# Experts unrolled by fours: tokens picked and put back by one-hot products in place of gathers and stores

## The chip, the cores and the metric

The kernel runs on one core of a Trainium2 chip. The metric is the device time of one execution in microseconds (us), the median over runs. The profile is taken by the hardware on one more execution; its span, from the first to the last instruction, is a little shorter than that execution's time.

## The reference, cut to what matters

One inference step of a two-layer decoder trunk for 320 tokens (256 of a prompt, 8 x 8 of samples), model width 1024, all in float32. Layer 0 is RMSNorm, a mixer of block-sparse attention and retention, and a mixture of experts; layer 1 is RMSNorm, a diagonal state-space model (S5) with a gated linear unit (GLU), and a mixture of experts; a final RMSNorm follows. The change concerns the two mixtures:

```python
def _hier_moe(x, w_group, b_group, w_expert, b_expert, w13, w2):
    xf = x.reshape(n * t, d)                                     # 320 tokens x 1024
    pg = softmax(xf @ w_group + b_group)                         # 4 groups
    g = argmax(pg); wg = pg[g]
    le_g = (xf @ w_expert + b_expert).reshape(n_tok, 4, 8)[g]    # 8 experts in the chosen group
    tv, ti = top_k(le_g, 2)
    we = softmax(tv) * wg                                        # two experts and two weights per token
    eid = g * 8 + ti
    ...
    hb = xf[toks] @ w13[e]                                       # w13[e]: 1024 x 1024 (gate 512, up 512)
    y = (silu(hb[:, :512]) * hb[:, 512:]) @ w2[e]                # w2[e]: 512 x 1024
    out[tok] += we * y
```

Each of the 32 experts of a layer has 6.29 MB of weights, 201 MB per layer, and is used by 20 tokens on average.

## The kernel before

A program is a chain of phases. In a phase each of the five engines (PE is TensorE, DVE VectorE, ACT ScalarE, POOL GpSimd, SP SyncE) runs its own instruction list, and semaphores order the work; a phase ends when all lists have ended (`nc.Block`). `Core.clear` is a phase of its own in which POOL sets used semaphores back to zero; before there is one, between the layers. Tokens lie in three tiles of 128, 128 and 64 rows: `h` is the residual (tokens on partitions), `xn` the normed rows, `xT` their transposes. Nearly all large loads are issued by SP, in program order on one queue.

**Start.** `norm_phase` for `n10` loads the tokens, norms and transposes them; its `ahead` issues the first four of twelve units of the projection weight (`win_ring`, L341), then the tables for rotations (L343) and, by `load_later`, those of the mixer (L602). The phase `in_proj_phases` then runs the projection (L477) with attention woven in; POOL there also writes zeros to the scratch tensor `yblk` (L389, L396).

**Expert layer.** `out_proj_phase` (layer 0) or `glu_phase` (layer 1) starts the first expert weights behind its own loads. `norm_phase` `n20` or `n21` norms the rows, stores `xn` to DRAM, and then starts the other weights (`start_rest`). `routing_phase` picks two experts per token, counts the tokens of each expert, and lays out blocks of 32 slots, one block per expert and more for an expert with over 32 tokens; `slot_tok` lists the token of each slot, `dest` the row of each token's two results in `yblk`, `experts` the expert of each block, `total` the number of blocks.

`experts_phase` is a loop over rounds of three blocks, up to `total` (`Fori` with `If`; `total` is a register). There are three buffers for w13 and three for w2 (18 MB, nine units of 2 MB). Per block:
- POOL copies the block's 32 token numbers (L1514) and issues an indirect gather of 32 rows of `xn` from DRAM (L1517).
- PE turns them (8 transposes into `xps`, L1531), DVE copies them to `xgT` (L1576).
- PE makes gate and up (L1537): 8 chunks of the 1024 inputs by 4 column strips, 32 products of 32 stationary columns on 256 moving ones, in two passes each. Four strips run beside each other.
- ACT takes the silu (L1566), DVE the product with up (L1578), PE turns the hidden rows (`hps`, L1549), DVE copies them (L1580), PE makes the down product (`yps`, L1556), DVE copies it to `y` (L1583).
- SP loads the weights of block b into the buffer of block b-3 when that is used (`ExpertWeights.load`: L1187 for the two halves of w13, L1183 for w2), and stores y of block b-3 in four DMAs of 32 KB (L1503).

PE waits for both halves of w13 at once:

```python
pe.wait_ge(w13_ready[p], 32 * i + 32)
```

**Back to the tokens.** In the next norm phase `Combination` gathers from `yblk` the two result rows of each token (six indirect gathers on POOL, L1601) and DVE adds them to `h` with their weights (six operations, L1609); ACT squares the rows (L260) after that.

## Time and profile before

| | |
|---|---|
| median of 3 runs | 1737.28 us (1736.96 to 1739.55) |
| profiled execution | 1732.96 us |
| its span | 1731.1 us |
| PE busy | 1178.1 us, 68% |
| DVE, ACT, POOL busy | 450.5, 249.8, 162.4 us |
| mean granted TensorE clock | 0.794 |
| DMA | 492.79 MB, mean 285 GB/s |
| two expert layers by the gate products' first and last start | 403.3 to 871, and 1223 to 1693 us |

Busy time is per engine and overlaps with that of the others. A share of the span is an average over stages that wait for different things, so the stages have to be read one by one. The granted clock is a fraction of 2.4 GHz; 0.5 is 1.2 GHz. "DMA share" is the busy share of the 16 DMA engines and can read a little over 1. Matmuls of float32 count as two instructions, transposes as one.

### The profile page before, as it was taken

The numbers are of one execution on the slowest core, as the hardware profiler recorded it, in microseconds if no ns is written. First come the engines' busy times: TensorE is split into PE (matmuls) and PEld (weight loads), VectorE is DVE, ScalarE is ACT, GpSimd is POOL, SyncE is SP. The second block draws the span as 40 slices with busy tenths as digits, with TensorE's granted clock in tenths as the row PEclk, the third lists the DMA queues.
The fourth block names the chain that finished last, engine by engine and source line by source line (L and its number), as shares of the span: only waits on it lengthen the run. The fifth ranks groups of instructions, "written<-read, shape, count | busy, mean of one in ns | idle before, by whom it ended". The sixth has DMA issues, their size and how long they took to land. (4 is left out here: it accounts for less than half of the span.)

```text
span 1731.1 us, 28355 instructions
## 1 busy us (share of the span) xinstructions
PE 1178.1 (68%) x10943; PEld 703.4 (41%) x10943; DVE 450.5 (26%) x1062; ACT 249.8 (14%) x383; POOL 162.4 (9%) x233
## 2 busy tenths in 40 slices
PE   5999887956766675666735357993676666666661
PEld 3555664343433333333325246533443333333331
DVE  1014554041110001010137997125110100100112
ACT  1010212011101101110114133202110110110011
POOL 1100001001000000000012900000100000000001
PEclk8999879957977777787765569895787877777776
DMA  9322354756999999999952002726699999999994
GB/s 320 122 97 74 126 167 164 316 194 241 397 418 415 412 412 416 412 407 411 427 151 59 1 1 99 270 101 242 255 403 411 413 408 411 415 412 408 413 427 138
DMA packets 88789, 492.79 MB, mean 285 GB/s; under 512 B 20508, under 2 KB 46364, under 8 KB 63484
## 3 DMA queue, kind: packets, MB, share of 16 engines
q1 hardware_dynamic: 80596, 472.56, 68.7%
q0 software_dynamic: 5696, 17.70, 3.1%
q10 hardware_dynamic: 2448, 1.87, 0.5%
q8 instruction: 32, 0.52, 0.1%
q14 instruction: 17, 0.14, 0.0%
HBM read 470.29 MB, written 21.79 MB: 284 GB/s over the span
## 5 line engine op out<-in xcount | busy, mean ns | idle before, releaser
L1537 PE MATMUL gu<-w,xgT_e 128*32 128x256 f32 x3456 | 293.8, 514 | 194.0 <-DMA w<-in_moe_w 188.1
L1537 PEld LDWEIGHTS gu<-w,xgT_e 128*32 128x32 f32 x3456 | 136.7, 146 | 331.2 <-DMA w<-in_moe_w 192.9
L1556 PE MATMUL yps<-w,hidT_e 128*32 128x256 f32 x2048 | 162.5, 473 | 24.6 <-DVE hidT_e L1580 24.6
L1578 DVE TENSOR_TENSOR hid_e<-gu,act_g_e 64x256 f32<-64x256 f32 x64 | 27.4, 428 | 559.0 <-ACT act_g_e L1566 559.0
L1566 ACT ACTIVATE act_g_e<-gu 64x256 f32<-64x256 f32 x64 | 24.0, 375 | 841.2 <-PE gu L1537 841.2
L477 PE MATMUL z_ps<-win_ring,xT 128*128 128x384 f32 x384 | 130.2, 496 | 8.2 <-PEq L224 8.2
L1549 PE MATMUL hps<-ident,hid_e 32*64 32x32 f32 x1024 | 73.2, 279 | 67.6 <-DVE hid_e L1578 67.6
L1549 PEld LDWEIGHTS hps<-ident,hid_e 32*64 32x64 f32 x1024 | 68.0, 209 | 96.5 <-issue 96.5
L1556 PEld LDWEIGHTS yps<-w,hidT_e 128*32 128x32 f32 x2048 | 71.6, 132 | 85.5 <-issue 33.6
L477 PEld LDWEIGHTS z_ps<-win_ring,xT 128*128 128x128 f32 x384 | 73.0, 194 | 58.2 <-issue 12.7
L1566 ACT ACT_TABLE_LOAD x64 | 82.1, 1283 | 39.3 <-issue 18.2
L1514 POOL COPY idx_e<-slot_tok 32x1 uint32 x64 | 11.5, 179 | 787.0 <-PE xps L1531 722.3
L1531 PEld LDWEIGHTS xps<-ident,xg_e 32*128 32x128 f32 x512 | 61.1, 198 | 44.6 <-issue 44.6
L1531 PE MATMUL xps<-ident,xg_e 32*128 32x32 f32 x512 | 68.1, 273 | 12.3 <-DMA xg_e<-scratch_xn,idx_e 12.3
L1583 DVE COPY y_e<-yps 128x256 f32<-128x256 f32 x64 | 27.2, 425 | 177.8 <-PE yps L1556 177.8
L1537 PE MATMUL gu<-wg_first,xgT_e 128*32 128x256 f32 x640 | 48.3, 468 | 21.6 <-DMA wg_first<-in_moe_w 20.4
L1517 POOL DMA_INDIRECT xg_e<-scratch_xn,idx_e x64 | 56.2, 879 | 50.9 <-POOL idx_e L1514 50.9
L1085 PE MATMUL op_acc<-wo,mixT 128*128 128x512 f32 (+1 forms) x144 | 55.1, 606 | 0.5 <-ACT mixT L1116 0.5
L1580 DVE COPY hidT_e<-hps 128x128 f32<-128x128 f32 x64 | 18.7, 292 | 85.0 <-PE hps L1549 85.0
L1537 PEld LDWEIGHTS gu<-wg_first,xgT_e 128*32 128x32 f32 x640 | 23.3, 134 | 42.9 <-DMA wg_first<-in_moe_w 21.3
L1984 PE MATMUL s_ps<-ident,s_fs 128*128 128x128 f32 x64 | 15.1, 384 | 37.0 <-DVEq L1945 37.0
L1576 DVE COPY xgT_e<-xps 128x256 f32<-128x256 f32 x64 | 27.2, 425 | 40.0 <-PE xps L1531 39.9
(362 smaller groups left out, 1231.5 us busy)
## 6 DMA issues: line engine op xcount, KB each, us to landing
w<-in_moe_w SPq DMA_DIRECT2D x172, 2048.0 KB, 36.7
wg_first<-in_moe_w SPq DMA_DIRECT2D x20, 2048.0 KB, 34.4
win_ring<-in_w_in_even SPq DMA_DIRECT2D x12, 1536.0 KB, 10.5
scratch_yblk<-y_e SPq DMA_DIRECT2D x256, 32.0 KB, 32.9
wo<-in_w_out_even SPq DMA_DIRECT2D x4, 1536.0 KB, 11.5
wg_first<-in_s_w_glu SPq DMA_DIRECT2D x2, 2048.0 KB, 10.6
wg_rest<-in_s_w_glu SPq DMA_DIRECT2D x2, 2048.0 KB, 13.6
scratch_yblk<-zero_rows POOLq DMA_DIRECT2D x8, 496.0 KB, 9.0
```

What stands on the lines that cost most here:

```text
L477: last = nc.tensor.matmul(zp[:, t, n % 2, 0:NB], k.xT[:, c, P * t:P * (t + 1)], wr[:, r, c, :], start=c == 0, stop=c == KC - 1)
L1085: last = nc.tensor.matmul(out, mixT[:, c, P * t:P * t + ROWS[t]], wo[:, c, half * 512:(half + 1) * 512], start=c == 0, stop=c == KM - 1)
L1517: nc.gpsimd.indirect_dma_start(xg[p][:], None, k.d["xn"], bass.IndirectOffsetOnAxis(ap=idx[p][:], axis=0)).then_inc(gathered[p], 16)
L1531: last = nc.tensor.transpose(xps[:, c, :], xg[p][:, c:D:KC], k.ident[0:SLOT, 0:SLOT])
L1537: last = nc.tensor.matmul(gu[p][STRIP[q], 0:WIDE], xgT[p][:, c, :], wa[p][:, c, WIDE * q:WIDE * (q + 1)], start=c == 0, stop=c == KC - 1)
L1549: last = nc.tensor.matmul(hps[64 * q:64 * q + 64, 0, j * SLOT:(j + 1) * SLOT], hid[strip, j:WIDE:4], k.ident[strip, strip], start=True, st ...
L1556: last = nc.tensor.matmul(yps[p][STRIP[q], 0:WIDE], hidT[:, j, :], wb[p][:, j, WIDE * q:WIDE * (q + 1)], start=j == 0, stop=j == 3)
L1566: nc.scalar.activation(act_g[HI, :], gu[p][0:64, 0:WIDE], ACT.Silu).then_inc(silu, 1)
L1576: nc.vector.tensor_copy(xgT[p][:], xps[:]).then_inc(x_copied, 1)
L1578: nc.vector.tensor_tensor(hid[HI, :], gu[p][HI, 0:WIDE], act_g[HI, :], ALU.mult).then_inc(hidden, 1)
L1580: nc.vector.tensor_copy(hidT[:].rearrange("p j n -> p (j n)"), hps[:, 0, :]).then_inc(h_copied, 1)
L1583: nc.vector.tensor_copy(y[p][:], yps[p][:, 0:WIDE]).then_inc(y_copied, 1)
```

## The change

- The loop over blocks becomes straight code over the 32 experts, one block of 32 slots each, whether an expert has tokens or not. `dest` is now 32 times the expert plus the slot. Blocks beyond the first of an expert (`more`) run behind all others, in a loop whose count is a register; it has up to 19 rounds of work and none where no expert has more than 32 tokens.
- The experts go by quads. For each quad DVE makes one-hot matrices of the tokens against 128 slots (`one_hots`: 6 comparisons of `lane` with the shifted `dest`, 6 sums and products, 3 combinations): `pick` (0 or 1) and `mixw` (the token's weight). `gathers` multiplies `xn`, which stays in SBUF, with `pick`: 8 chunks by 3 token tiles, 24 products of 128 moving columns, into `xps`; DVE and ACT copy one half each. This replaces the xn store, the indirect gather and the eight transposes per block.
- `back_turns` transposes `mixw` (three transposes); `combine_products` multiplies it with the quad's 128 result rows `y4`, in five outputs of 512 columns, and DVE adds these to `h` (six operations). This replaces the y stores, `yblk`, its zeros, and `Combination`.
- Gather of quad q+1 stands behind the gate product of expert 4q+1, combination of quad q-1 behind that of expert 4q, the turn of `mixw` ahead of that of expert 4q+2.
- Weights: `WeightRing`, nine units of 2 MB (w13 in two halves, then w2), each with a semaphore of its own; a unit is loaded when the one nine before it is used. PE waits for the two halves of w13 apart. The last three (layer 0) or four units (layer 1) of the first nine are issued in `ahead` of the norm, behind the router's loads; in layer 0 they take the place of the projection weight `wo`.
- `y` is copied by DVE and ACT, two strips each.
- A `k.clear()` more in each layer, ahead of `moe_layer`. The S5 phase's loads no longer wait for the gathers.
- The tables and `load_later` move from `ahead` of the first norm into the projection phase's SP list, ahead of the projection units that it loads.

The core of the diff:

```diff
@@ in_proj_phases
         def ahead(sp):
-            for r in range(RING):
+            for r in range(SLOTS_IN):
                 sp.dma_start(wr[:, r], w[:, :, r * NB:(r + 1) * NB]).then_inc(w_ready[r], 16)
-            for t, name in ((rope, "rope"), (xpos, "xpos"), (causal, "causal")):
-                sp.dma_start(t[:], k.c[name]).then_inc(tables, 16)
-            load_later(sp)
...
             @block.sync
             def _(sp):
-                for n in range(RING, BLOCKS):
+                for t, name in ((rope, "rope"), (xpos, "xpos"), (causal, "causal")):
+                    sp.dma_start(t[:], k.c[name]).then_inc(tables, 16)
+                load_later(sp)
+                for n in range(SLOTS_IN, BLOCKS):
...
-                nc.gpsimd.memset(zero[:], 0.0).then_inc(zeroed, 1)
...
-                for n in range(LOTS):
-                    pool.dma_start(lots[n], zero[0:rows // LOTS]).then_inc(cleared, 16)
@@ weights
+class WeightRing:
...
+    def load(self, sp, unit):
+        slot = unit % RING
+        sp.dma_start(self.slots[slot], self.source(unit // UNITS, unit % UNITS)).then_inc(self.k.ring_ready[self.li][slot], 16)
+
+    def wait(self, pe, unit):
+        pe.wait_ge(self.k.ring_ready[self.li][unit % RING], 16 * (unit // RING + 1))
@@ moe_layer
+                for unit in range(ahead_units, RING):
+                    ring.load(sp, unit)
...
-            norm_phase(k, f"n2{li}", k.i["norm2"][li], "pc", rows, ahead, (xn, stored), weights.start_rest)
+            norm_phase(k, f"n2{li}", k.i["norm2"][li], "pc", None, ahead, (xn, None))
@@ experts_phase, SP
+                for unit in range(RING, UNITS * NE):
+                    e, what = divmod(unit - RING, UNITS)
+                    if what == 0:
+                        sp.wait_ge(first_used, e + 1)
+                    elif what == 1:
+                        sp.wait_ge(gate_up, e + 1)
+                    else:
+                        sp.wait_ge(y_done, e + 1)
+                    ring.load(sp, unit)
@@ experts_phase, PE
+        def gathers(rows_of, n):
+            for c in range(KC):
+                for t in range(TILES):
+                    r = ROWS[t]
+                    last = nc.tensor.matmul(xps[:].rearrange("p a b -> p (a b)")[:, c * n:(c + 1) * n], xn[0:r, t, c:D:KC],
+                                            rows_of[0:r, t, 0:n], start=t == 0, stop=t == TILES - 1)
+            return last
...
+                gather(0)
+                for b in range(NE):
+                    q, i = divmod(b, QUAD)
+                    x = xgT[q % 2][:, :, SLOT * i:SLOT * (i + 1)]
...
+                    if i == 2:
+                        turn_back(q)
+                    ring.wait(pe, UNITS * b)
+                    gate_up_products(pe, x, units, gu[b % 2], 0).then_inc(first_used, 1)
+                    ring.wait(pe, UNITS * b + 1)
+                    gate_up_products(pe, x, units, gu[b % 2], 1).then_inc(gate_up, 1)
+                    if i == 0 and q:
+                        combine(q - 1)
+                    if i == 1 and q + 1 < QUADS:
+                        gather(q + 1)
+                    pe.wait_ge(hidden, b + 1)
...
+                    hidden_turns().then_inc(h_turned, 1)
+                    pe.wait_ge(h_copied, b + 1)
...
+                    ring.wait(pe, UNITS * b + 2)
+                    down_products(units[2]).then_inc(y_done, 1)
+                combine(QUADS - 1)
@@ experts_phase, DVE
+                one_hots(dsh[:, 0], P, 0)
+                dve.sem_inc(picked, 1)
+                x_copy(0)
+                for b in range(NE):
...
+                    V.tensor_tensor(hid[HI, :], gu[b % 2][HI, 0:WIDE], act_g[HI, :], ALU.mult).then_inc(hidden, 1)
+                    if i == 0 and q:
+                        add_all(q - 1)
+                    if i == 1 and q + 1 < QUADS:
+                        x_copy(q + 1)
+                    dve.wait_ge(h_turned, b + 1)
+                    V.tensor_copy(hidT[:].rearrange("p j n -> p (j n)"), hps[:, 0:P]).then_inc(h_copied, 1)
+                    dve.wait_ge(y_done, b + 1)
...
+                    own.inc(V.tensor_copy(y4[q % 2][STRIP[i], 0:WIDE], yps[STRIP[0], 0:WIDE]))
+                    V.tensor_copy(y4[q % 2][STRIP[i], WIDE:2 * WIDE], yps[STRIP[1], 0:WIDE]).then_inc(ycopied_v, 1)
+                    if i == 0 and q + 1 < QUADS:
...
+                        one_hots(dsh[:, q + 1], P, (q + 1) % 2)
+                        dve.sem_inc(picked, 1)
+                add_all(QUADS - 1)
@@ program
-            moe_layer(k, 0, rows, routes[0], weights, place)
+            out_proj_phase(k, mix, wo, early)
+            k.clear()
+            moe_layer(k, 0, routes[0], ring, place, RING - 3)
```

## Rows read from the trace of the kernel before

**Rows 1.** The page, part 2: TensorE's busy tenths in 40 slices of 43.3 us.
```profile
PE   5999887956766675666735357993676666666661
```

**Rows 2.** Windows: us, busy time (x instructions) per engine, clock, DMA share, GB/s.
```profile
core 0: us, PE busy (x) PEld busy (x) DVE busy (x) ACT busy (x) POOL busy (x), PEclk, DMA share, GB/s
...
24.00:28.00 4.00, 4.00 (x7) 2.18 (x7) 0.00 (x0) 0.00 (x0) 3.69 (x7) 0.50 1.08 365
...
865.00:870.00 5.00, 3.96 (x48) 1.99 (x52) 0.00 (x0) 0.00 (x0) 0.00 (x0) 0.66 0.88 357
...
305.00:330.00 25.00, 25.00 (x67) 8.85 (x64) 0.00 (x0) 0.00 (x0) 0.00 (x0) 1.00 1.01 430
480.00:560.00 80.00, 50.03 (x583) 27.70 (x586) 7.76 (x20) 8.29 (x10) 5.25 (x10) 0.78 1.01 416
840.00:860.00 20.00, 15.69 (x178) 8.70 (x172) 2.29 (x6) 3.32 (x4) 0.00 (x0) 0.76 1.01 427
```

**Rows 3.** Timeline of ScalarE, layer 0: start us, us, instruction [idle before, releaser].
```profile
430.36 0.38 ACT L1566 ACTIVATE act_g_e<-gu 64x256 f32<-64x256 f32 x1 [8.08 <-PE gu L1537]
440.11 0.38 ACT L1566 ACTIVATE act_g_e<-gu 64x256 f32<-64x256 f32 x1 [7.97 <-PE gu L1537]
...
491.83 0.38 ACT L1566 ACTIVATE act_g_e<-gu 64x256 f32<-64x256 f32 x1 [14.83 <-PE gu L1537]
...
871.16 0.38 ACT L1566 ACTIVATE act_g_e<-gu 64x256 f32<-64x256 f32 x1 [13.07 <-PE gu L1537]
```

**Rows 4.** Timeline of SP: the first weight loads of layer 0's loop.
```profile
407.15 2.79 SPq L1187 DMA_DIRECT2D w<-in_moe_w  x2
```

**Rows 5.** DMA issues: out<-in, queue, count, KB each, median us to landing.
```profile
w<-in_moe_w SPq DMA_DIRECT2D x172, 2048.0 KB, 36.7
...
win_ring<-in_w_in_even SPq DMA_DIRECT2D x12, 1536.0 KB, 10.5
...
xg_e<-scratch_xn,idx_e POOLq DMA_INDIRECT x64, 7.3
```

**Rows 6.** Groups by line, 860 to 1731 us: count | busy us, mean ns | idle.
```profile
L1531 PE MATMUL xps<-ident,xg_e 32*128 32x32 f32 x264 | 35.1, 273 | 6.3 <-DMA xg_e<-scratch_xn,idx_e 6.3
...
L2196 PE MATMUL glu_ps<-wg_rest,token_rows 128*128 128x512 f32 x64 | 27.7, 594 | 0.0
...
L308 PE MATMUL turned_ps_n<-ident,token_rows 128*128 128x128 f32 (+1 forms) x24 | 4.6, 369 | 11.6 <-DVE token_rows L289 11.6
...
L2230 DVE TENSOR_TENSOR glu_b<-glu_ps,bglu 128x512 f32<-128x512 f32 (+1 forms) x6 | 4.2, 692 | 0.2
```

**Rows 7.** Timeline, layer 0, from the end of routing to the first gate product.
```profile
391.99 0.17 DVE L1420 CAST dest<-destf_r 128x6 uint32<-128x6 f32 x1
...
393.14 0.65 DVE L1428 TENSOR_SCALAR ohb_r<-ohb_r,token 128x108 f32<-128x108 f32 x3
...
403.30 6.00 PE L1537 MATMUL gu<-w,xgT_e 128*32 128x256 f32 x64 [0.60 <-DVE xgT_e L1576]
```

**Rows 8.** Timeline, from layer 0's last down product into the next norm.
```profile
873.67 1.93 PE L1556 MATMUL yps<-w,hidT_e 128*32 128x256 f32 x32 [0.39 <-DVE hidT_e L1580]
...
883.61 1.28 ACT L252 ACT_TABLE_LOAD   x1 [12.08 <-PEq L180]
...
901.09 0.17 DVE L283 TENSOR_SCALAR ss_n<-ss_n 128x4 f32<-128x4 f32 x1 [1.27 <-ACT s_cs L260]
```

**Rows 9.** Timeline of the kernel's start.
```profile
3.37 9.98 SPq L341 DMA_DIRECT2D win_ring<-in_w_in_even  x4
...
15.54 0.42 DVE L294 COPY xT<-turned_ps_n 128x256 f32<-128x256 f32 x1 [0.38 <-PE turned_ps_n L308]
...
22.85 0.43 SPq L602 DMA_DIRECT2D mixer_heads<-table_heads  x1
...
23.73 23.59 PE L477 MATMUL z_ps<-win_ring,xT 128*128 128x384 f32 x64 [8.23 <-PEq L224]
```

**Rows 10.** DMA queues from 400 to 480 us: packets, MB, share of 16 engines.
```profile
q8 instruction: 3, 0.05, 0.2%
```

More of the change, by code:

```diff
@@ L196, in ps, with norm_phase @@
         return ctx.enter_context(self.nc.psum_tensor(name, shape, F32))
-def norm_phase(k, tag, gain, chunks, store, ahead=None, later=None, behind=None, gain_at=None, combine=None):
+def norm_phase(k, tag, gain, chunks, store, ahead=None, later=None, behind=None, gain_at=None):
     nc = k.nc
@@ new lines, in experts_phase @@
+        one = [sb(f"one{j}", [P, TILES, P]) for j in range(2)]
+        pick = [sb(f"pick{b}", [P, TILES, P]) for b in range(2)]
+        part = sb("part", [P, TILES, P])
+        mixw = [sb(f"mixw{b}", [P, TILES, P]) for b in range(2)]
+        back = [sb(f"back{b}", [P, NTOK]) for b in range(2)]
+        xgT = [sb(f"xgT{b}", [P, KC, P]) for b in range(2)]
+        act_g, hid = sb("act_g", [P, WIDE]), sb("hid", [P, WIDE])
+        hidT = sb("hidT", [P, 4, SLOT])
+        y4 = [place.all[:, D * b:D * (b + 1)] for b in range(2)]
@@ new lines, in experts_phase, with h_part, gate_up_products @@
+        m_added, m_own, passed = k.sem("m_added"), k.sem("m_own"), k.sem("m_passed")
+        PER_MORE = 21
+        def h_part(t, half):
+            return k.h[0:ROWS[t], t, half * 512:(half + 1) * 512]
+        def gate_up_products(pe, x, units, out, half):
+            for c in range(4 * half, 4 * half + 4):
+                for q in range(STRIPS):
+                    at = (c % 4) * D + WIDE * q
+                    last = nc.tensor.matmul(out[STRIP[q], 0:WIDE], x[:, c, :], units[half][:, at:at + WIDE],
+                                            start=c == 0, stop=c == KC - 1)
+            return last
@@ new lines, in combine_products, with more @@
+        def combine_products(m, to, of, y, n):
+            t, half = OUTS[m]
+            lhs = of[0:n, P * t:P * t + ROWS[t]]
+            if t < 2:
+                return nc.tensor.matmul(to[:], lhs, y[0:n, half * 512:(half + 1) * 512], start=True, stop=True)
+            for h in range(2):
+                last = nc.tensor.matmul(to[64 * h:64 * h + 64, :], lhs, y[0:n, h * 512:(h + 1) * 512], start=True, stop=True)
+            return last
+        def more(eng, body):
+            total = eng.value_load(route["total"][:], min_val=0, max_val=MORE)
+            with eng.Fori(0, MORE_ROUNDS) as i:
+                with eng.If(MORE_ROUND * i < total):
+                    for j in range(MORE_ROUND):
+                        with eng.If(MORE_ROUND * i + j < total):
+                            body(MORE_ROUND * i + j)
@@ L1522, in _, with load @@
+                sp.wait_ge(y_done, NE)
+                def load(b):
+                    sp.wait_ge(m_y, b + 1)
+                    e = sp.value_load(route["experts"][0:1, bass.ds(b, 1)], min_val=0, max_val=NE - 1)
+                    for what in range(UNITS):
+                        sp.dma_start(ring.slots[what], ring.source(e, what)).then_inc(m_ready, 16)
+                more(sp, load)
+                sp.sem_inc(passed, 1)
             @block.tensor
             def _(pe):
-                pe.sem_inc(x_turned, BUFS)
@@ L1562, in _, with x_copy @@
+                more(pe, extra)
             @block.scalar
             def _(act):
-                def step(i, p, b):
-                    act.wait_ge(gate_up, b + 1)
-                    nc.scalar.activation(act_g[HI, :], gu[p][0:64, 0:WIDE], ACT.Silu).then_inc(silu, 1)
-                blocks(act, step)
+                def x_copy(q):
+                    act.wait_ge(gathered, q + 1)
+                    S.copy(xgT[q % 2][:, 4:8].rearrange("p c n -> p (c n)"), xps[:, 1]).then_inc(xcopied_a, 1)
@@ new lines, in add_all @@
+                def add_all(q):
+                    for m in range(NO):
+                        n = NO * q + m
+                        dve.wait_ge(combed, n + 1)
+                        if q:
+                            dve.wait_ge(added, n)
+                        adds(cps[n % 2], m, added)
+                own.do(V.tensor_tensor(dsh[:].rearrange("p q t j -> p q (t j)"),
+                                       route["dest"][:].rearrange("p t j -> p (t j)").unsqueeze(1).broadcast_to([P, QUADS, 2 * TILES]),
+                                       route["quad"][:].unsqueeze(2).broadcast_to([P, QUADS, 2 * TILES]), ALU.subtract))
@@ L1622, in s5_layer @@
+                more(dve, step)
+def s5_layer(k, zT, gain, rows, glu, room):
     with k.phase() as sc:
@@ L2265, in program, with early @@
                 even_mixer_phase(k, z, mix, qt, tables, tables_ready)
-            weights = ExpertWeights(k, 0)
-            early = [(which, b) for b in range(2) for which in ("w13", "w2")]
-            weights.place(memory, *early)
-            out_proj_phase(k, mix, lambda sp: weights.start(sp, *early))
-            moe_layer(k, 0, rows, routes[0], weights, place)
+            slots = k.sb(memory, "ring0", [P, RING, 4096])
+            ring = WeightRing(k, 0, [slots[:, r] for r in range(RING)])
+            wo = slots[:, RING - 3:].rearrange("p r n -> p (r n)").rearrange("p (c n) -> p c n", c=KM)
+            def early(sp):
+                for unit in range(RING - 3):
+                    ring.load(sp, unit)
+            out_proj_phase(k, mix, wo, early)
+            k.clear()
+            moe_layer(k, 0, routes[0], ring, place, RING - 3)
         k.clear()
```

521 lines of the change are left out of this document (264 added, 257 removed).

## The prediction

> **What bounds the kernel now.** I read the page's slices first: TensorE's row [rows 1] stands at 5 to 7 in two long runs, slices 10 to 19 and 29 to 38, and these are the two expert layers: it is not what they wait for. The table by stretch [rows 2] tells what is: from 480 to 560 us all 16 DMA engines are busy (share 1.01) and move 416 GB/s, while TensorE is busy 50 of 80 us at a mean granted clock of 0.78. So the experts run at the pace of their weights. The timeline of ScalarE gives the pace: one silu per expert block, 24 blocks from 491.83 to 871.16 us, 15.81 us each [rows 3]. The first experts, whose weights lie loaded already, come every 9.75 us (430.36 to 440.11): that is what the engines need with TensorE warm. There are 64 silus and so 32 blocks in each layer: no expert has over 32 tokens, and the changed kernel's rounds for surplus blocks will run empty.
>
> Each layer is then a sum of three: a head (routing until the first weight buffer comes free, 407.15 us in layer 0 [rows 4]), a stream (87 units of 2 MB after the nine that lie ready), and a tail (last unit until the next norm has its sums of squares). In layer 0 the last weights land at about 869.4 us (the stretch from 865 to 870 has a share of 0.88 [rows 2]), so the stream takes 462.3 us. Layer 1 repeats this, and I use layer 0's numbers for both.
>
> **Stream.** Both kernels hold nine units, free them in the same order, and load 2,048 KB at a time [rows 5]. What leaves is the traffic beside the weights: per expert an indirect gather of 32 rows of 4 KB and four stores of 32 KB, 0.26 MB beside 6.29 MB of weights. By bytes at an unchanged 416 GB/s an expert would need 15.1 us. But the gathers cost more than bytes: from 840 to 860 us there are stores and no gathers any more (POOL idle), and the engines move 427 GB/s [rows 2]; from 305 to 330 us, with weights alone, 430. I take 430: 87 x 2.097 MB / 430 GB/s = 424.3 us. Unrolling adds instruction fetch. In the 80 us in which the loop's body of three experts is first run, the instruction queue moves 3 packets, 0.05 MB [rows 10], so one block of 16 KB per expert: 0.5 MB a layer, 1.3 us. With 0.4 us for a thin start (while TensorE frees the first units one by one) the stream takes 426.0: **36.3 us less** per layer. Bounds: 15.1 us per expert gives 440 us with the fetches and 22 less; 434 GB/s, a little above any row, 40 less.
>
> The Trainium skill (DMA: Bandwidth & Descriptors, Where 436 GB/s comes from) says that for transfers from HBM to SBUF the HBM side binds, at about 358 GB/s for one core. By that the stream would be 509.6 us and the change could not bring it under the old 462.3. The trace disagrees: 416 GB/s in mixed traffic, 430 in weights alone [rows 2], so it gets no chance below.
>
> **Does TensorE keep up?** An expert's weights now come every 14.65 us, a quad's (four experts') every 58.6. A warm expert was 9.75 us; its eight transposes (35.1 us for 264, so 1.06 [rows 6]) and the wait for their copy (0.6) go, leaving 8.1, or 32.3 a quad. Added per quad: the gather, 24 products of 128x128 on 128 columns, which as f32 run as two passes each, 48. The trace has no such product; the nearest are the norm's transposes of the same token rows, 24 in 4.6 us, 0.19 each [rows 6]. A pass of 128 columns cannot be under its weight load, so 0.19 is the low end and 9.2 us; if load and pass did not overlap at all, about 0.3 and 14.4. I take 9.5, plus 1.9 in which it waits for the one-hots (DVE starts them after the y copy), less the 1.1 of silu wait that it covers. The combination: five outputs of 512 columns, two passes each at 0.43 (GLU, 27.7 us / 64), paced by six DVE adds of 0.69 [rows 6]: 4.0 beyond what it covers. Turning the weights back: 0.6. Sum 47.2 of 58.6. Cold, the streaming part (gate, up, down and combination, some 23 us of it) doubles: 70. At the mean clock of before, 0.78, it is 24 + 23/0.78 = 53.5; the break-even clock is 0.67. A busier TensorE waits less before each expert, so I expect the clock to stay at or above 0.78. A lump of gather and combination makes TensorE up to 11 us late; a weight's landing takes 36.7 us from its issue [rows 5], so some seven units are under way and the queue does not run dry. On DVE about 15 us of work per quad, on ScalarE less: no bound.
>
> **Head.** Before, 11.3 us lay between the dest cast (391.99) and the first gate product (403.30) [rows 7]: one-hots over blocks, a product that makes the slot list, the indirect gather, its transposes. These go, and small steps ahead of the cast, 0.6 us. After it now come the copy of the expert list 0.2, a phase change 0.6, the one-hots (shifted slots, 6 comparisons, 6 sums and products, 3 combinations over 128 columns, each at 0.22 to 0.3 by the nearest row, 0.65 for three of 108 columns) 4.4, the first gather 9.5 and its copy 0.7: 15.4, less 0.6 ahead of it. So +3.5. The first half of the gate product, which frees the first unit, then runs warm: 3.85 us before (407.15 less 403.30), about 1.9 now. A new semaphore clear between projection and norm costs 0.3 (a plain phase change) to 3, an estimate from the 8 us between the last product and the next norm [rows 8], most of which are copy and stores; I take 1.3. Together **+2.8 us** per layer, from 0 to +9.
>
> The xn stores and the extra wait for them leave the queue; the norm's own work hides them. The last three or four units are now issued ahead of the norm's products, behind the router's small loads on the same queue; nothing waits for them before the experts begin.
>
> **Tail.** Before: last weights at 869.4, the last down product from 873.67 to 875.60, then y copy, stores and their landing, phase end and clear; the norm begins at 883.61, gathers y from DRAM, adds it six times, and has its sums at 901.09 [rows 8]: 31.7 us. After: the two halves of w13 are waited for apart, so the last down product ends 3.0 us after the last weights (half a gate product behind the half that landed 4.9 earlier, 2.6 of silu, turn and copies, 1.9). Then y copies 1.0, first combination product 1.0, six adds at 0.72 and gaps 4.6, empty rounds and phase end 2.5, sqrt table and three squares 5.0: 17.1. **-14.6 us** per layer; from -17 to -9 by the empty rounds, which no row shows (0.3 to 8).
>
> **Start.** The norm's block ends when SP has issued its queue. SP issues the four projection units until 13.35 and tables until 23.3 us, while DVE's last copy ends at 15.96; the first projection product starts only at 23.73 [rows 9]. The diff moves these tables into the next block. The first projection unit lands at about 14 (issued at 3.37; 10.5 us is the median of such a load [rows 5]), so products start at about 16.4: -7.3 us. The clock is then still up: before, the first 4 us ran at 0.50 and held 7 products [rows 2], against 57 in the other 19.6 us [rows 9]: -1.6. From there TensorE's slices are 9, 9, 9 and 8 [rows 1], so the gain stays. **-8.9 us**, -5 to -10. The zero rows on POOL (4 MB) go as well and hid behind TensorE.
>
> **Sum.** -8.9 + 2 x (2.8 - 36.3 - 14.6) = -105.1 us. The profiled execution took 1732.96 us (span 1731.1); it becomes 1627.9. The median of the runs, 1737.28, is 4.3 above it: **1632 us**.
>
> **Rivals.**
> (a) The rate does not rise: the stream goes on at 15.1 us per expert. For: the long stretch of the stream stays at 416 [rows 2]. Against: 427 as soon as the gathers end. 2 x 14 us dearer: 1660. Chance 0.15.
> (b) TensorE becomes the bound, in part: gather passes at 0.3 us and a clock under 0.7 make a quad 59 to 66 us. For: the clock falls to 0.5 whenever TensorE has waited. Against: warm it needs 47. 1640 to 1730, typically 1690. Chance 0.07.
> (c) The other side: unrolled code has to be fetched through full DMA engines. Transfers of a separate queue land in 7.3 us there (the gathers, median [rows 5]), and the loop, once its three blocks were there [rows 10], ran without. One block per 12 us of work is hidden if it is asked for ahead; if each made TensorE wait 7.3 us, an expert would take 11.8 + 7.3 = 19.1 us, the stream 554 and the kernel 1632 + 2 x 128 = 1888. It decides from 16.5 us per expert, where two streams of 29 experts make up the 105 us: a wait of 4.7 us per block. A TensorE that stays cold, 70 a quad or 17.5 an expert, would lie beyond it too, at 1795. Against: the three blocks that were fetched between 400 and 480 us, at full DMA, left the experts at 9.75 us. Chance of slower, by fetch or by cold clock, 0.09.
> The Trainium skill (Runtime: NRT & Kernel Launch, Instruction fetch mechanics) says that the sequencer fetches the next 16 KiB while it runs the current one, and that straight code suits this better than branches. The three blocks above agree.
>
> **Chances.** The forecast, 1614 to 1648, 0.66; (a) 0.15; (b) 0.07; slower 0.09; better than 1614, 0.03. The likeliest gives the time; up to 1678, which takes in (a) with its bounds, 8 in 10 are held: 1614 to 1678. A change under 0.2% (3.5 us) could not be told from none here, and only the seam between (b) and (c) lies there: faster 0.90, same 0.02, slower 0.08.
>
> **What would show it.** Right: silus 14.6 to 14.8 us apart in the stream at 425 to 430 GB/s and a DMA share of 1; first gate product of layer 0 some 4 us later after the end of the projection; 17 us from last weights to the sums of the next norm; the first projection product at 16 to 17 us. Wrong: a DMA share under 1 in the stream, with TensorE busy nearly all the time (b) or idle without a releaser (c); 416 GB/s or less at share 1 (a).

## The result and the profile after

The changed kernel takes 1686.28 us (median of 4 runs, 1685.71 to 1686.48), the kernel before 1737.12 beside it: a ratio of 0.9713, with 95% interval 0.9686 to 0.9739. It is faster, but by 51 us and not by the 105 forecast; 1686 lies above the range of 1614 to 1678. The profiled span went from 1731.1 to 1684.6 us, 46.5 less.

The page's 40 slices of the changed kernel answer to [rows 1]:

```profile
PE   7999887957999999899745457995699989998873
...
PEclk9999878965778877877865578896677887788886
DMA  7422554742799999999932002635289999999992
```

TensorE's digit in the expert layers (slices 9 to 19 and 29 to 38) is now 7 to 9, and in layer 0 the DMA engines reach 9 only in slice 11, two slices in. The page's costliest group is the gather:

```profile
L1434 PE MATMUL xps<-pick_e,token_rows 128*128 128x128 f32 (+1 forms) x768 | 254.7, 483 | 30.0 <-DVEq L1646 16.9
L1434 PEld LDWEIGHTS xps<-pick_e,token_rows 128*128 128x128 f32 (+1 forms) x768 | 201.7, 327 | 85.6 <-issue 42.5
```

254.7 us over 16 quads are 15.9 each, where the forecast took 9.5. Layer 0 by stretches (busy time of each engine, granted clock, DMA share, rate), beside [rows 2]:

```profile
core 0: us, PE busy (x) PEld busy (x) DVE busy (x) ACT busy (x) POOL busy (x), PEclk, DMA share, GB/s
404.00:420.00 16.00, 14.44 (x176) 7.51 (x176) 4.03 (x17) 2.43 (x5) 0.00 (x0) 0.72 0.71 287
420.00:440.00 20.00, 18.50 (x80) 14.24 (x80) 2.49 (x8) 0.96 (x2) 0.00 (x0) 0.58 0.70 297
440.00:460.00 20.00, 17.30 (x235) 9.50 (x231) 3.11 (x8) 2.64 (x7) 0.00 (x0) 0.82 0.84 339
460.00:480.00 20.00, 18.25 (x220) 10.12 (x213) 10.29 (x28) 2.22 (x6) 0.00 (x0) 1.00 1.00 424
480.00:500.00 20.00, 19.61 (x109) 13.83 (x113) 1.81 (x4) 1.74 (x4) 0.00 (x0) 0.57 1.01 431
```

Read the last two columns downwards. From 460 us the weights come at 424 to 431 GB/s with a share of 1, as forecast. Before that the share is 0.70 and 0.84: the queue has nothing to load, for 6 and 3 us. These first microseconds, in which units of the ring begin to come free, are called the ramp below. The stretches with the gather (420 to 440, 480 to 500) are also those with the low clock.

The head, on TensorE's timeline (start, duration; compare the first gate product in [rows 7]):

```profile
387.16 16.26 PE L1434 MATMUL xps<-pick_e,token_rows 128*128 128x128 f32 x48 [8.51 <-DVEq L1646]
404.20 6.35 PE L1410 MATMUL gu<-ring,xgT_e 128*32 128x256 f32 x64 [0.78 <-DVE xgT_e L1624]
...
416.44 3.68 PE L1410 MATMUL gu<-ring,xgT_e 128*32 128x256 f32 x64
```

The gather takes 16.26 us, and the first gate product is still cold: 6.35 us, where the second takes 3.68. The tail, on VectorE's timeline (compare [rows 8]):

```profile
858.20 0.69 DVE L1629 TENSOR_TENSOR h<-comb,h 128x512 f32<-128x512 f32 x1 [2.17 <-PE comb L1449]
...
863.61 0.69 DVE L1632 TENSOR_TENSOR h<-comb,h 64x512 f32<-64x512 f32 x1
864.34 0.17 DVE L1674 TENSOR_SCALAR dmore_e<-dest 128x6 f32<-128x6 f32 x1
872.83 0.06 DVE L266 MEMSET ss_n<- 128x4 f32 x1 [8.32 <-PEq L180]
877.55 0.17 DVE L272 TENSOR_SCALAR ss_n<-ss_n 128x4 f32<-128x4 f32 x1 [4.66 <-ACT s_cs L253]
```

`dmore` is the last work of the experts, and the next norm begins 8.32 us later: empty rounds, the end of the block, and the clear. The surplus loop always goes through five rounds with a test in each (20 blocks for the 19 that are possible), whatever the count is.

Stage by stage:

| stage | forecast | measured | from, before to after |
|---|---|---|---|
| start, to VectorE's last add of the output projection | -8.9 | -7.6 | ends 352.85, 345.27 |
| head, layer 0, from there to the first load | +2.8 | +8.3 | loads start 407.15, 407.90 |
| stream, layer 0, to the last weights | -36.3 | -21.8 | 462.3, 440.5 long |
| tail, layer 0, to the sums of the next norm | -14.6 | -2.5 | 31.7, 29.2 long |
| S5 and GLU, to the start of the norm ahead of the experts | 0 | -1.5 | 271.7, 270.2 long |
| layer 1, from there to the sums of the last norm | -48.1 | -21.4 | 550.6, 529.2 long |
| sum | -105.1 | -46.5 | |

### The profile page after: what moved, and what is told of

The parts are those of the page before. It is cut to its first block and busy times, and to the rows that moved or that the text cites. A ratio compares the mean times of both kernels' runs of the same rounds, so it can differ in the third digit from the quotient of the medians.

```text
span 1684.6 us, 26396 instructions
## 1 busy us (share of the span) xinstructions
PE 1376.3 (82%) x11415; PEld 853.2 (51%) x11415; DVE 559.9 (33%) x1374; ACT 233.1 (14%) x481; POOL 76.9 (5%) x88
## 3 DMA queue, kind: packets, MB, share of 16 engines
q8 instruction: 95, 1.56, 0.4%
## 5 line engine op out<-in xcount | busy, mean ns | idle before, releaser
L1434 PE MATMUL xps<-pick_e,token_rows 128*128 128x128 f32 (+1 forms) x768 | 254.7, 483 | 30.0 <-DVEq L1646 16.9
L1434 PEld LDWEIGHTS xps<-pick_e,token_rows 128*128 128x128 f32 (+1 forms) x768 | 201.7, 327 | 85.6 <-issue 42.5
L1410 PE MATMUL gu<-ring,xgT_e 128*32 128x256 f32 x3456 | 217.5, 406 | 23.8 <-DMA ring<-in_moe_w 22.2
L1410 PEld LDWEIGHTS gu<-ring,xgT_e 128*32 128x32 f32 x3456 | 117.8, 118 | 115.8 <-issue 29.0
L1426 PE MATMUL yps<-ring,hidT_e 128*32 128x256 f32 x1376 | 121.2, 512 | 21.3 <-DVE hidT_e L1659 19.4
L1663 DVE COPY token_rows<-yps 32x256 f32<-32x256 f32 x64 | 26.6, 415 | 185.7 <-PE yps L1426 185.7
L1426 PEld LDWEIGHTS yps<-ring,hidT_e 128*32 128x32 f32 x1376 | 51.5, 138 | 65.1 <-issue 27.6
L1449 PE MATMUL comb<-token_rows,back_e 128*128 128x512 f32 x128 | 66.2, 654 | 1.9 <-DVE token_rows L1664 1.9
L1061 PE MATMUL op_acc<-ring,mixT 128*128 128x512 f32 (+1 forms) x144 | 56.4, 617 | 0.5 <-ACT mixT L1092 0.5
L1587 ACT ACTIVATE act_g_e<-gu 64x256 f32<-64x256 f32 x64 | 24.1, 376 | 226.5 <-PE gu L1410 226.5
L1629 DVE TENSOR_TENSOR h<-comb,h 128x512 f32<-128x512 f32 x64 | 44.2, 691 | 20.5 <-PE comb L1449 20.5
```

Of the source, the lines that this page charges most:

```text
L1061: last = nc.tensor.matmul(out, mixT[:, c, P * t:P * t + ROWS[t]], wo[:, c, half * 512:(half + 1) * 512], start=c == 0, stop=c == KM - 1)
L1410: last = nc.tensor.matmul(out[STRIP[q], 0:WIDE], x[:, c, :], units[half][:, at:at + WIDE], start=c == 0, stop=c == KC - 1)
L1426: last = nc.tensor.matmul(yps[STRIP[q], 0:WIDE], hidT[:, j, :], w2[:, at:at + WIDE], start=j == 0, stop=j == 3)
L1434: last = nc.tensor.matmul(xps[:].rearrange("p a b -> p (a b)")[:, c * n:(c + 1) * n], xn[0:r, t, c:D:KC], rows_of[0:r, t, 0:n], start=t == ...
L1449: return nc.tensor.matmul(to[:], lhs, y[0:n, half * 512:(half + 1) * 512], start=True, stop=True)
L1587: S.activation(act_g[HI, :], gu[b % 2][0:64, 0:WIDE], ACT.Silu).then_inc(silu, 1)
```

## The experiments

The first theory after the result was this: the gather costs 15.9 us a quad because TensorE runs cold in it (0.50 inside it) and its load and pass do not overlap; that lump of work starves the queue in the ramp; and the empty rounds cost some 4 us a layer. The rivals: the strided operand loads slowly; the transfers or instruction fetch hold the stream; the gap in the tail is the end of the block. All runs below are of the changed kernel with one edit unless said otherwise; "ratio" is to the kernel before, run beside them.

**Where the gather's time goes.** The stationary operand takes other columns of `xn`, first neighbouring ones:

```diff
-  matmul(xps[...], xn[0:r, t, c:D:KC], rows_of[0:r, t, 0:n], ...)
+  matmul(xps[...], xn[0:r, t, c * P:(c + 1) * P], rows_of[0:r, t, 0:n], ...)
```

> The gather's stationary operand is 128 neighbouring columns of xn in place of every eighth column; so other inputs are picked than the reference's, and only the time is of use. My theory: a quad's gather takes 15.9 us (254.7 us of xps products / 16) because TensorE's granted clock stands at 0.50 through it and a pass's weight load and its 128 columns don't overlap, 0.33 us per pass; the step between elements plays no part. Then the first gather stays at 16.3 us and the time at 1686 (1682 to 1690). Rival: the strided operand is loaded slowly. Then the gather falls to about the 9.5 us that I had predicted, the head by 6.8 us per layer and the ramp with it, and the time is 1655 to 1675.

Measured: 1673.34 us (2 runs), ratio 0.9634 (0.960 to 0.9668). Its page:

```profile
L1434 PE MATMUL xps<-pick_e,token_rows 128*128 128x128 f32 (+1 forms) x768 | 154.5, 337 | 23.2 <-DVEq L1646 16.9
L1434 PEld LDWEIGHTS xps<-pick_e,token_rows 128*128 128x128 f32 (+1 forms) x768 | 117.9, 210 | 63.8 <-DVEq L1646 17.4
```

9.7 us a quad: the forecast's 9.5. My theory falls and the rival stands, but for the first gather of each layer, which still runs at clock 0.50 and takes 15.06 us. What the rest turns on is the load at full clock. In the changed kernel the second gather begins warm; these are its loads from 422 to 423 us, and the stretches around (columns as above):

```profile
L1434 PEld LDWEIGHTS xps<-pick_e,token_rows x4: 309/336/338, 421.7 to 422.6; 128*128 128x128 f32 x2, 64*128 64x128 f32 x2
...
422.00:423.00 1.00, 1.00 (x4) 0.81 (x4) 0.00 (x0) 0.00 (x0) 0.00 (x0) 1.00 0.92 393
423.00:424.00 1.00, 1.00 (x5) 0.95 (x4) 0.00 (x0) 0.00 (x0) 0.00 (x0) 0.67 1.00 426
424.00:425.00 1.00, 1.00 (x4) 0.63 (x3) 0.00 (x0) 0.00 (x0) 0.00 (x0) 0.50 1.11 475
```

and with neighbouring columns, from 422 us on:

```profile
L1434 PEld LDWEIGHTS xps<-pick_e,token_rows x18: 183/188/193, 421.9 to 424.9; 128*128 128x128 f32 x12, 64*128 64x128 f32 x6
...
426.00:428.00 2.00, 2.00 (x14) 1.52 (x14) 0.00 (x0) 0.00 (x0) 0.00 (x0) 1.00 1.01 434
```

At clock 1.00 a load of every eighth column takes 336 ns, one of neighbours 188 (medians). In the changed kernel the clock falls to 0.50 here some 2 us into the gather, and all fourteen later gathers end at or near 0.50; with neighbours it stays at 1.00 in thirteen of them. In the other one, the second of layer 1, it falls to 0.50 as well and the gather takes 13.53 us. Does the cost of a load grow with the distance?

```diff
+  step 2: xn[0:r, t, 256 * (c // 2) + c % 2:256 * (c // 2 + 1):2]
+  step 4: xn[0:r, t, 512 * (c // 4) + c % 4:512 * (c // 4 + 1):4]
```

> The gather's stationary operand takes every second column of xn (256 columns for two chunks); other inputs are picked than the reference's, only the time is of use. The run with neighbouring columns had 0.188 us per weight load at clock 1.0, every eighth column 0.337. My theory: the load pays for each stretch of memory that holds a single one of its values. The Trainium skill (SBUF, Door 1: The DMA port swizzle) puts such a stretch at 16 bytes and asks for two reads in each; by that a step of 2 costs nothing. Expected from the rows alone: between the two ends, 0.188 and 0.337 us; I take 0.19 to 0.21, no fall of the clock in the second gather, and 1673 (1669 to 1678). Rival: any step breaks the load: 0.30 or more, the clock falls to 0.50, and 1686.

> The same with every fourth column. My theory: each stretch then holds one value as it does with every eighth, so the load costs as much: 0.33 us, the clock falls to 0.50 in each gather, and the time is that of the changed kernel, 1686 (1681 to 1690). Rival: the cost grows with the distance, so that half the step is about half way: 0.24 to 0.28 us, and 1676 to 1681.

Step 2, then step 4, each with loads that began at full clock and the stretch around them:

```profile
L1434 PEld LDWEIGHTS xps<-pick_e,token_rows x44: 189/193/197, 472.1 to 479.9; 128*128 128x128 f32 x28, 64*128 64x128 f32 x16
...
472.00:480.00 8.00, 8.00 (x46) 6.22 (x44) 0.30 (x1) 0.00 (x0) 0.00 (x0) 1.00 1.01 427
```

```profile
L1434 PEld LDWEIGHTS xps<-pick_e,token_rows x8: 305/328/332, 415.9 to 417.9; 128*128 128x128 f32 x6, 64*128 64x128 f32 x2
...
417.00:418.00 1.00, 1.00 (x4) 0.82 (x4) 0.00 (x0) 0.00 (x0) 0.00 (x0) 1.00 0.92 393
```

Loads at clock 1.00 for steps of 1, 2, 4 and 8 (medians): 188, 193, 328, 336 ns. The means over the whole runs, 210, 216, 322 and 327, mix both levels of the clock and would not show it by themselves, since at 0.50 a load of neighbours takes 333 too. So the cost jumps between a step of 2 and of 4 floats and does not grow with the distance. The Trainium skill (SBUF — State Buffer, Door 1: The DMA port swizzle) describes lines of 16 bytes that want two reads each; these four numbers agree with that, though the same paragraph calls a step of 4 floats free, which it is not here. Weighed in the prediction, that paragraph would have been a reason to take a value near the gather's high bound. Two parts missed: with step 2 the second gather of layer 0 fell to clock 0.50 (13.66 us; the later ones 8.85, one of them 9.33), and with step 4 the time, 1676.93 us (ratio 0.9661, 0.9633 to 0.9689), lies in the rival's range; step 2 gave 1672.78 (0.9637, 0.9609 to 0.9665), so by time the two can't be told apart. The theory for step 4 stands on the loads alone. Part of its time is seen: 2.4 us are gained before the routing ends, where the edit does nothing yet, and layer 0's last silu to the next sums takes 25.0 us against 28.1, its last products being warm.

Is it the step alone, or the step together with a cold start? Three products of 512 columns, whose result nobody uses, keep TensorE at work while VectorE makes the first one-hots:

```diff
+                for n in range(3):
+                    matmul(cps[0][:], k.ident[:], k.h[:, 0, 0:512], start=True, stop=True)
                 gather(0)
```

> The changed kernel with the three products ahead of the first gather, and nothing else: the gather reads every eighth column. My theory: such a weight load takes 0.34 us at clock 1.0 as at 0.50, so the first gather stays at 16 us though it begins warm, the clock falls in it to 0.50 within some microseconds, and the first gate product is cold again: 1685 to 1689, against 18 us gained by the same three products where the columns are neighbours. Rival: the step is slow only together with the low clock; then the first gather takes 9 to 10 us and the time is 1668 to 1674.

Measured: 1688.93 us, ratio 0.9733 (0.9709 to 0.9756). Loads of the first gather, and two stretches of it:

```profile
L1434 PEld LDWEIGHTS xps<-pick_e,token_rows x11: 309/334/338, 392.0 to 394.9; 128*128 128x128 f32 x7, 64*128 64x128 f32 x4
...
392.00:393.00 1.00, 1.00 (x5) 0.88 (x4) 0.00 (x0) 0.00 (x0) 0.00 (x0) 1.00 0.00 0
395.00:400.00 5.00, 5.00 (x16) 3.89 (x17) 0.00 (x0) 0.00 (x0) 0.00 (x0) 0.52 0.00 0
```

The gather's first microsecond still runs at 0.50, but from 392 to 395 us the clock is 1.00, loads take 334 ns all the same, and from 395 to 400 it is down to 0.52. The gather takes 15.66 us. So the step alone does it; and so does the low clock alone, as the first gather with neighbours showed (333 ns a load, 15.06 us). Only neighbours at full clock give the short load. With the step, with the low clock, and with neither, a pass takes about as long as its load: 0.33, 0.31 and 0.18 us.

**What the stream lost.** The seven later gathers are left out (their quads work on the first one's tokens), or only moved:

```diff
-                    gathers(pick[q % 2], P).then_inc(gathered, 1)
+                    if q: pe.sem_inc(gathered, 1)
+                    else: gathers(pick[q % 2], P).then_inc(gathered, 1)
```

> Only the first quad's tokens are picked; the seven gathers behind it are left out (their quads work on what the first one left), so TensorE loses 7 x 15.9 us per layer. My theory: the stream lost 14 us per layer between its first issue and its steady rate, because the first units come free too slowly while TensorE is in the second gather; from then on it ran at 427 GB/s. Then DMA share is 1.0 from the first 10 us of the stream on, it takes 426 to 428 us in place of 440.5, and the time is 1686 - 2 x 13 = 1660 (1654 to 1668). Rival: what held the stream is the transfers themselves or instruction fetch, and TensorE's lumps don't matter: 1682 to 1688.

```diff
-                    if i == 1 and q + 1 < QUADS:      # PE: gather(q + 1); DVE, ACT: x_copy(q + 1)
+                    if i == 3 and q + 1 < QUADS:
```

> The gather of the next quad, and its copies, stand behind the gate product of the quad's fourth expert in place of its second; nothing else. My theory: the queue ran dry because only five units had come free (8 to 20 us into the stream) when TensorE went into the second gather for 16 us. Two experts later eleven units are free by then and last until 462 us, so the ramp loses nothing; TensorE itself needs 54.9 us per quad without its waits for DMA, so it saves at most the 8.7 us that it waited for weights: 6 to 9 us per layer, 1686 - 15 = 1671 (1667 to 1677). Rival: TensorE alone is the bound and the place of its lumps doesn't matter: 1684 to 1688.

Measured: 1667.56 us without them (ratio 0.9592, 0.9561 to 0.9622) and 1671.78 with them moved (0.9625, 0.9603 to 0.9647). The ramp of the moved one, to be read against the stretches above:

```profile
420.00:440.00 20.00, 16.56 (x223) 8.98 (x219) 6.00 (x23) 2.41 (x7) 0.00 (x0) 0.83 1.01 426
440.00:460.00 20.00, 19.87 (x120) 15.02 (x111) 1.56 (x4) 1.19 (x3) 0.00 (x0) 0.65 1.01 428
```

The share is 1.01 where it was 0.70 and 0.84, with every gather as long as before: 14.5 us came from the place alone. Taking the later gathers away altogether gave at most some 4 more (the two intervals overlap), so behind the ramp the stream is bound by its transfers, at 426 and 428 GB/s in the stretches shown. Two gathers that happened to run at 0.50 say the same: layer 0's stream is 430.3 us long with neighbours, where the second gather took 8.52 us, and 437.6 with step 2, where it took 13.66; in layer 1, where it is the other way round (13.53 and 8.85), the whole layer takes 525.6 and 516.5 us.

**What the tail lost.** One test around the loop of surplus rounds, on each engine:

```diff
+            with eng.If(total > 0):
                 with eng.Fori(0, MORE_ROUNDS) as i:
```

> One test of the count around the loop of surplus rounds, on each of the four engines that have it; nothing is left out. My theory: of the 8.3 us (layer 0, with the clear) and 5.7 us (layer 1) between DVE's last step in the experts and the next norm, 3 to 4.5 us are seven empty rounds; they go, and the time is 1686 - 8 = 1678 (1676 to 1681). Rival: these microseconds are the end of the block and the fetch of the next phase's instructions, and not the rounds: 1685 to 1687.

Measured: 1682.01 us, ratio 0.9686 (0.9663 to 0.9709). VectorE's timeline at the end of both layers:

```profile
864.17 0.17 DVE L1675 TENSOR_SCALAR dmore_e<-dest 128x6 f32<-128x6 f32 x1
869.39 0.06 DVE L266 MEMSET ss_n<- 128x4 f32 x1 [5.05 <-PEq L180]
...
1666.39 0.17 DVE L1675 TENSOR_SCALAR dmore_e<-dest 128x6 f32<-128x6 f32 x1
1668.53 0.06 DVE L266 MEMSET ss_nf<- 128x4 f32 x1 [1.97 <-PEq L1464]
```

From `dmore` to the next norm: 5.2 and 2.1 us, where it was 8.5 and 5.9. The empty rounds, five by the kernel's constants and not seven as in the expectation, cost 3.3 and 3.8 us; what is left is the block's end (2.1) and, in layer 0, 3.1 more. A clear stands there and not behind layer 1, so I put these 3.1 down to it; no run leaves it out. The rows give 7.1 us as expected, the time only 4.3, and 1682.01 lies just above the theory's range: from those sums to layer 1's, S5 and GLU took 2.6 us longer in this profile, which I can't explain.

**What the head lost.** Now the norm writes `xn` by chunk, so that the right inputs are neighbours; with the test of the run above:

```diff
-   scalar_tensor_tensor(out=xn[0:r, t, :], in0=k.h[0:r, t, :], ..., in1=g[0:r, :])
+   scalar_tensor_tensor(out=xn[0:r, t, :].rearrange("r (c p) -> r c p", c=KC),
+                        in0=k.h[0:r, t, :].rearrange("r (p c) -> r c p", c=KC), ..., in1=g[0:r, :].rearrange("r (p c) -> r c p", c=KC))
```

> The norm ahead of the experts writes xn by chunk (input 8p + c at column 128c + p), so that the stationary operand of the gather is 128 neighbouring columns and still the right inputs; and one test stands around the surplus rounds. Nothing is left out. My theory, after the run with neighbouring columns (a weight load of 0.19 us at clock 1.0, against 0.34 at any clock with every eighth column, and no fall of the clock): gather 9.7 us per quad but 15 for the first, which runs cold; the stream full from its first 10 us. Time: 1673 less 7 for the empty rounds, 1666 (1662 to 1670). Rival: reads with a step cost VectorE in the norm what TensorE gains: 1671 or more.

That gave 1665.15 us, ratio 0.9581 (0.956 to 0.9601). To it the three products that warm TensorE were added:

> As the kernel before it in this call, and TensorE does three products of 512 columns on nothing's account (into a buffer that is overwritten later) while VectorE makes the first one-hots. My theory: the head is late because the first gather and the first gate product run at clock 0.50 (15.1 and 6.3 us; warm they are 9.2 and 3.6). If some 5 us of dense work raise the clock, each layer's head is 8 us shorter: 1666 - 16 = 1650 (1646 to 1656). Rival: it doesn't rise, as it didn't in 15 us of the first gather, and the work only delays the gather by 0 to 1 us: 1665 to 1669.

1646.93 us, ratio 0.9485 (0.9469 to 0.9502). First gather and gate product without and with them:

```profile
389.85 15.06 PE L1439 MATMUL xps<-pick_e,token_rows 128*128 128x128 f32 x48 [8.51 <-DVEq L1652]
405.69 5.67 PE L1415 MATMUL gu<-ring,xgT_e 128*32 128x256 f32 x64 [0.79 <-DVE xgT_e L1630]
```

```profile
385.81 4.48 PE L1518 MATMUL comb<-h,ident 128*128 128x512 f32 x6 [4.67 <-PEq L1229]
390.13 8.42 PE L1439 MATMUL xps<-pick_e,token_rows 128*128 128x128 f32 x48
399.33 5.35 PE L1415 MATMUL gu<-ring,xgT_e 128*32 128x256 f32 x64 [0.78 <-DVE xgT_e L1632]
```

Both as expected, but for the gate product, which is only a little faster (the clock is 0.65 from 400 to 404 us). Where the loads are slow by their step the same three products gained nothing (1688.93 against 1686.28); here they gain 18 us.

**The start.** The tables go back ahead of the first norm:

```diff
     def ahead(sp): ...
+        for t, name in (rope, xpos, causal): sp.dma_start(t[:], k.c[name]).then_inc(tables, 16)
+        load_later(sp)
     def _(sp):
-        for t, name in (rope, xpos, causal): ...
-        load_later(sp)
```

> The tables for the rotations and the mixer are loaded ahead of the first norm again, as in the kernel before; the rest is the changed kernel. My theory: the projection's first product waits for the end of the norm's block, and so for SP, 7.6 us longer (23.7 us in place of 16.1), and nothing behind makes up for it: 1686 + 8 = 1694 (1691 to 1697). Rival: the later projection units or attention set the end of that part, and the move is worth nothing: 1685 to 1688.

1691.49 us, ratio 0.9742 (0.9721 to 0.9764), 5 us slower than the changed kernel. The first projection product starts 8.4 us later than the changed kernel's 16.09:

```profile
24.48 7.73 PE L454 MATMUL z_ps<-win_ring,xT 128*128 128x384 f32 x15 [9.10 <-PEq L224]
```

The norm ahead of the experts begins 8.2 us later too (354.61 against 346.40), so nothing is given back up to there. Behind layer 0 the norm begins only 2.9 us later (875.77 against 872.83): 5 us are made up within that layer, and why is open. So the 7.6 us that the start gained are worth about 5 in the end.

**A better form.** The one-hot becomes the stationary operand and `xn` the moving one; two copies, then eight transposes behind the next expert's gate product; with the one test:

```diff
-  24 x matmul(xps[...chunk c], xn[0:r, t, c:D:KC], pick[0:r, t, :])
+   6 x matmul(xps[:, half], pick[0:r, t, :], xn[0:r, t, half * 512:(half + 1) * 512])
+  copy xps to xg (DVE, ACT);  8 x transpose(xps[...chunk c], xg[:, c:D:KC], ident)
```

> The one-hot matrix becomes the stationary operand and xn the moving one: 12 passes of 512 columns give the 128 rows, VectorE and ScalarE copy them, and 8 transposes behind the next expert's gate product turn them; and one test stands around the surplus rounds. Nothing is left out. My theory: a quad's picking takes 5.2 us (12 passes at 0.43) and 1.8 for the transposes in place of 15.9; the first one, cold, 10.2 + 2.4 + two copies of 0.7, against 17.0: 3 us less per layer. With the stream full from its start and 7 us for the empty rounds: 1662 (1657 to 1667). Rival: the second trip through a copy keeps TensorE waiting and the stream no better than in the changed kernel: 1675 to 1680.

> One-hot as the stationary operand, xn moving in 512 columns, one test around the surplus rounds, and the three products on nothing's account ahead of the first. My theory: the first picking ran cold only for its first 6 us or so, since products of 512 columns raise the clock themselves; with the clock up from the start its 12 passes take 5.2 us in place of 8.6: 1646 - 2 x 3.5 = 1639 (1634 to 1643). Rival: the products delay the picking by as much as they speed it: 1645 to 1649.

1645.82 us, ratio 0.946 (0.9443 to 0.9477), and with the warming products 1642.06, ratio 0.9468 (0.9448 to 0.9487): the two can't be told apart. The first missed its range on the good side; the second lies in its range, but the gain that it forecast is not shown. The head of the first:

```profile
389.28 10.32 PE L1500 MATMUL xps<-token_rows,pick_e 128*128 128x512 f32 x12 [8.53 <-DVEq L1679]
400.36 1.13 PE L1508 MATMUL xps<-ident,xg_e 128*128 128x128 f32 x8 [0.77 <-ACT xg_e L1594]
402.21 3.66 PE L1412 MATMUL gu<-ring,xgT_e 128*32 128x256 f32 x64 [0.72 <-DVE xgT_e L1657]
```

I had priced transposes and gate product cold. They run warm: during this picking the clock rises (0.50 up to 398 us, 0.95 from 398 to 400), while in the runs without warming products it stood at 0.50 through 48 passes of 128 columns. The first picking takes 10.32 us, not the 8.6 that the second expectation starts from; with the warming products it takes 6.22.

## Why the prediction was wrong, by its own steps

**Right.** The rate of the stream: 424 to 431 GB/s once it is full, where 430 was taken; rivals (a) and (c) did not come true, and the instruction queue moves 1.56 MB in 95 packets, some 1 MB more than before, as costed. The surplus rounds ran empty. TensorE kept up behind the ramp: from 480 to 820 us it was busy for 310 of 340 us at a DMA share of 1.01, and the mean clock, 0.79, stayed at or above 0.78 as expected. The start: -7.6 of -8.9, with the first projection product at 16.09 (16 to 17 forecast); putting the tables back costs 8.2 us up to the experts.

**Does TensorE keep up: the gather at 9.5 us a quad.** This step failed. The gather takes 15.9 us a quad, and the loss in the ramp follows from that; the head loses most of its microseconds to the low clock whatever the operand, and the tail's loss has other causes. It was priced by the norm's transposes of the same rows. But a transpose doesn't feel the step. Loads of transposes with every eighth column, in the changed kernel at clock 0.50 and in the run with swapped operands and warming products at 1.00 (466.00 to 467.20 us):

```profile
L297 PEld LDWEIGHTS turned_ps_n<-ident,token_rows x15: 185/226/226, 352.0 to 354.8; 128*128 128x128 f32 x15
```

```profile
L1508 PEld LDWEIGHTS xps<-ident,xg_e x8: 186/193/205, 466.0 to 466.8; 128*128 128x128 f32 x8
```

With neighbours a transpose's load takes 227 ns at 0.50 (the kernel by chunk), so the step costs it nothing. A float32 product does feel it: 336 against 188 at full clock. That puts the gather above even its high bound of 14.4. The low bound's rule, that a pass can't be under its load, about holds (8.52 us for 48 passes with neighbours, 0.178 each at loads of 188 ns); what was wrong is the load. Why transpose and product differ is not settled here. With the strided loads the clock falls too, to 0.58 and 0.57 in 20 us with a gather, though TensorE was busy for 18.5 and 19.6 of them; so the clock does not fall only "whenever TensorE has waited", as rival (b) has it. That rival, with passes at 0.3 us and 1690 us as its typical time, had 0.07. It came nearest in time and in the price of a pass, but not in its mechanism: TensorE was not the bound of the long stream.

**"The queue does not run dry."** In steady state it does not; in the ramp it did, since only five units had come free when the first long lump began. The step reckoned with a full queue. Moving the lump gave 14.5 us back in both layers together. Of the 14.5 us that layer 0's stream alone is short, 9 lie in the ramp (the shares of 0.70 and 0.84) and about 3 in the rate, 427 GB/s in place of 430.

**Head.** The term "first gather 9.5" was mis-sized by 6.8 us: cold passes take 0.31 us even with neighbouring columns (15.06 / 48). The first gate product did not get its warm half. The head came to +8.3 in layer 0. With neighbours and warming products, the gather takes 8.42 and the stretch from the dest cast to the first gate product 14.6 us (384.75 to 399.33), where 15.4 was forecast.

**Tail.** The mechanism held (no stores, no gathers behind the last product), its sizes did not. Measured against forecast, from the last weights (848.4, with the DMA engines' last, partly busy microseconds counted by their share): the last down product starts 2.9 us later than forecast (its weights' last part comes late; TensorE waited for it until 852.41); it, the copies and the first product of the combination take 1.9 more, the adds 1.5 more (paced by products at clock 0.50), "empty rounds and phase end" 8.5 where 2.5 were taken: 3.3 rounds, 2.1 end, 3.1 probably the clear. Together, with 0.3 less for the norm, 12 us: a gain of 14.6 became one of 2.5, outside its own bounds of 9 to 17.

**Sum.** The span fell short by 58.6 us: 1.3 in the start, 32.1 in layer 0 (5.5 head, 14.5 stream, 12.1 tail), 26.7 in layer 1, less 1.5 in S5 and GLU. With neighbouring columns, warming products and one test (1646.93) 39 us of the 54 between result and forecast are back; what is left lies mostly in the tail, in layer 0 still 24.1 us long where 17.1 were forecast. The operand alone gave 13 of the 54 (1673.34).

## What to carry to other kernels

Price a float32 product by a product with the same operand layout, not by a transpose, and lay out the stationary operand so that its columns are neighbours or nearly so. Price work that starts behind a pause, as the first gather does here, at the low clock. A lump of work on an engine with slack on average still costs its length where a ring of buffers is just being refilled: put it where enough units have come free. Code that "runs empty" has a price; put one test around it.

## What was not expected of the hardware

- A float32 weight load of 128 columns: 188 ns at clock 1.00 with neighbours, 336 with every eighth column at 1.00, and about 333 for either at 0.50. At 1.00 by step 1, 2, 4, 8: 188, 193, 328, 336 ns. The load of a transpose with every eighth column at 1.00: 193.
- 15.06 us of back-to-back 128-column passes left the granted clock at 0.50; in another run, after 4.5 us of 512-column products, it was 1.00 from 390 us on; in a third it rose only some 9 us into such products. Within strided gathers that began at 1.00 it fell to 0.50 with TensorE busy throughout.
- Five empty rounds of a loop with tests cost 3.3 to 3.8 us. The way to the next phase took 5.2 us with a semaphore clear between and 2.1 without; another clear, ahead of the mixture in layer 0, cost 0.8 (the norm begins 1.13 us behind the last add, 0.33 before).
